# Second mixer's attention: two heads a step, three steps deep, by row and column halves

**Profiler page.** How to read it: one execution, slowest core, us unless ns; L and a number is a source line. 1 busy time by engine, 2 the same in 40 slices (tenths; PEclk the granted TensorE clock), 3 DMA queues, 4 the chain that set the end, 5 groups by cost and what they waited for, 6 DMA issues and landing times.

```text
span 2236.1 us, 33248 instructions
## 1 busy us (share of the span) xinstructions
PE 2174.6 (97%) x12389; PEld 1855.7 (83%) x12389; DVE 1557.3 (70%) x2794; ACT 1300.9 (58%) x2160; POOL 91.7 (4%) x52
## 2 busy tenths in 40 slices
PE   8999999999999999999999998999999999989998
PEld 7888988888888966888788887878887888978886
DVE  6777787677667464766776766667666766867765
ACT  6665766555555265655565566446555655566554
POOL 0001000000003210000000001100001000000001
PEclk9999999999999999999999998999999999999999
DMA  6553345554553431455455341135544554435552
GB/s 262 189 200 135 132 161 198 198 191 177 183 185 143 173 104 57 152 180 196 151 209 186 135 163 57 47 115 214 183 177 175 196 182 155 153 120 191 185 202 80
DMA packets 64954, 362.97 MB, mean 162 GB/s; under 512 B 7512, under 2 KB 8280, under 8 KB 32792
## 3 DMA queue, kind: packets, MB, share of 16 engines
q1 hardware_dynamic: 64368, 360.31, 44.5%
q10 hardware_dynamic: 296, 0.27, 0.0%
q0 software_dynamic: 128, 0.26, 0.0%
HBM read 359.77 MB, written 1.05 MB: 161 GB/s over the span
## 4 chain that ended last, share of the span: by engine, by line
PE 80%; DVE 12%; ACT 5%; issue 1%; DMA 0%; POOL 0%; DVEq 0%; ACTq 0%; SPq 0%; POOLq 0%
PE ps L202 78%; DVE WL L120 5%; ACT work L192 2%; PE ps L207 2%; DVE work L120 2%; ACT WH L192 2%; DVE work L131 1%; ACT XBt L192 1%; DVE XBt L131 1%; DVE small L131 1%; DVE small L120 1%; DVE work L125 0%; DVE small L127 0%; ACT L192 0%; DMA ring<-wts 0%
## 5 line engine op out<-in xcount | busy, mean ns | idle before, releaser
L202 PE MATMUL ps<-XBt,WH 128*128 128x512 f32 (+1 forms) x4208 | 1214.7, 355 | 16.5 <-DVE WL L120 6.7
L120 DVE TENSOR_TENSOR WL<-ring,WH 128x1024 fp32r<-128x1024 f32 x636 | 784.5, 1233 | 376.2 <-ACT WH L192 332.0
L192 ACT ACTIVATE WH<-ring 128x1024 fp32r<-128x1024 f32 x664 | 703.4, 1059 | 358.2 <-PE ps L202 298.1
L202 PE MATMUL ps<-XBt,WL 128*128 128x256 f32 x3384 | 896.6, 280 | 0.0
L202 PEld LDWEIGHTS ps<-XBt,WH 128*128 128x128 f32 x4208 | 730.6, 190 | 125.2 <-DVE XBt L131 13.5
L202 PEld LDWEIGHTS ps<-XBt,WL 128*128 128x128 f32 x3384 | 642.5, 190 | 26.2
L202 PE MATMUL ps<-WH,HHt 128*128 128x512 f32 x712 | 279.3, 392 | 0.2
L202 PE MATMUL ps<-WL,HHt 128*128 128x512 f32 x712 | 277.1, 389 | 0.0
L202 PE MATMUL ps<-WH,HLt 128*128 128x512 f32 x712 | 274.6, 389 | 0.0
L192 ACT ACTIVATE work<-ps 128x256 f32<-128x256 f32 (+5 forms) x450 | 184.3, 412 | 74.6 <-PE ps L202 37.2
L192 ACT ACTIVATE work<-work 128x256 f32<-128x256 f32 (+6 forms) x222 | 98.8, 445 | 181.2 <-DVE work L120 176.9
(11 more groups left out here) (134 smaller groups left out, 1206.3 us busy)
## 6 DMA issues: line engine op xcount, KB each, us to landing
ring<-wts SPq DMA_DIRECT2D x248, 1024.0 KB, 5.8
ring<-wts SPq DMA_DIRECT2D x179, 512.0 KB, 3.8
ring<-wts SPq DMA_DIRECT2D x1, 1152.0 KB, 5.1
ct<-cons SPq DMA_DIRECT2D x1, 1086.5 KB, 5.9
Xt<-x SPq DMA_DIRECT2D x4, 256.0 KB, 5.7
out<-Xt SPq DMA_DIRECT2D x4, 256.0 KB, 2.0
work<-wts SPq DMA_DIRECT2D x1, 512.0 KB, 4.6
ring<-wts SPq DMA_DIRECT2D x2, 256.0 KB, 2.7
```

The source lines that it names most:

```text
L120: self.done(self.e and self.e.tensor_tensor(out, a, b, op), inc)
L192: self.done(self.e and self.e.activation(out, a, f, **kw), inc)
L202: inst = self.e and self.e.matmul(out, l, r, start=start, stop=stop)
```

**Old kernel.**

- time, median of 3 (range): 2238.29 us (2236.08 to 2239.67)
- span of the profiled execution: 2236.1 us
- TensorE busy: 2174.6 us (97%)
- weight loads of TensorE: 1855.7 us (83%)
- VectorE busy: 1557.3 us (70%)
- ScalarE busy: 1300.9 us (58%)
- GpSimd busy: 91.7 us (4%)
- chain that ended last, by engine: PE 80%, DVE 12%, ACT 5%, issue 1%
- moved by DMA: 362.97 MB, mean 162 GB/s

**Reference program.**

```python
def nsa_mixer(xn, ...):                       # xn: 1 x 256 x 1024
    q, kc, vc, ks, vs, kw, vw, gates = split(xn @ w_in)
    q = q * dk ** -0.5                        # dk = 64, g = 4 groups, r = 4 heads each
    kc, vc = compress_blocks(kc, ...), compress_blocks(vc, ...)
    gates = sigmoid(gates + b_gate)
    p_cmp = masked_softmax(q . kc, cmp_end <= t)
    o_cmp = p_cmp @ vc
    o_slc = masked_softmax(q . k_sel, key_idx <= t) @ v_sel
    o_win = masked_softmax(q . k_win, win_mask) @ v_win
    out = gates[0] * o_cmp + gates[1] * o_slc + gates[2] * o_win
    return out @ w_out                        # 1024 x 1024
```

**Patch.** A step now handles one branch of two heads that share a result bank (16 steps), in `heads_pe`, `heads_act` and `heads_dve`, in place of `att_pe`, `att_act` and `att_dve`; other mixers still use those. Scores of step n, transposes of step n-2 and results of step n-3 are made in one step. The scores alternate between the heads, that is between rows 0 to 63 and 64 to 127 of the array; the results alternate between columns 0 to 63 and 64 to 127; the compressed product is one for both heads, with 128 columns instead of 64. On VectorE the inverse sum, the gate and the scaling are done for both heads at once, by tensor_tensor with broadcast operands. The output product's first half (quarters 0 and 1) has PSUM banks of its own and is added to X inside the loop; quarters 2 and 3 have theirs. The transposed probabilities and the scores of three steps are kept. The steps of the side work are set anew.

```diff
-            SM, PT, st = v3(buf(4 * 384), 4), v3(buf(2 * 384), 2), sm(32)
+            SM = buf(3 * 768).rearrange("p (k e c) -> p k e c", k=3, e=2)
+            PT, st = buf(2 * 768).rearrange("p (k e c) -> p k e c", k=2, e=2), v3(sm(36), 3)
+            gates = GT.rearrange("p i (g r b) -> p g i r b", g=4, r=4)
             w4 = raw("nsa_w2").rearrange("p (n m d) -> p n m d", n=2, m=2)
...
-            jobs = []
-            for s in range(16):
-                r, a, g = slice(64 * (s % 2), 64 * (s % 2) + 64), s // 8, s // 8 * 2 + s % 2
-                h = 4 * g + s // 2 % 4
-                for n in range(2):
-                    def compressed(P, o, s=s, a=a):
-                        P.wait_ge("nsa.pct1", "nsa.vc.e1", "nsa_v.1.e0", "nsa_v.1.e1")
-                        P.mm(o[:, 0:256], VC[0:120, s * 64:s * 64 + 64], PCT[0:120, a, :], True, False)
-                    jobs.append(dict(q=lambda i, s=s, r=r: QT[r, s // 2, hs(i)], k=KS[n][r, a, :], needs=("nsa_k0.0.e", "nsa_k1.0.e"),
-                                     vw=(), sc=lambda i: -0.125, mask=CAUS, gate=lambda i, h=h, n=n: GT[:, i, h * 3 + 1 + n:h * 3 + 2 + n],
-                                     v=lambda kt, g=g, n=n: VS[:, kt, n * 256 + g * 64:n * 256 + g * 64 + 64], ow=(),
-                                     bank=f"nsa.O{s // 2}", rows=r, open=s % 2 == 0 and n == 0,
-                                     pre=None if n else compressed, start=False, stop=n == 1,
-                                     fin=(OT[:, s // 2, :], f"nsa.ot{s // 2}") if s % 2 and n else None))
-            back = by_quarters(t, OT, ("nsa.ot1", "nsa.ot3", "nsa.ot5"), (16, 21, 30),
-                               ((19, 20, 21, 22), (23, 24, 25, 26), (32, 33, 34, 35)), 26)
...
+            def scores_pe(P, n):
+
+                m, b = n // 2, n % 2
+                for e in range(2):
+                    ps.take(f"nsa.s{n}{e}")
+                P.wait_ge("nsa_k0.0.e", "nsa_k1.0.e", *ps.free(f"nsa.s{n}0"), *ps.free(f"nsa.s{n}1"))
+                for i in range(2):
+                    for e in range(2):
+                        r, c = slice(64 * e, 64 * e + 64), slice(128 * i, 128 + 256 * i)
+                        P.mm(ps[f"nsa.s{n}{e}"][:, c], QT[r, m, hs(i)], KS[b][r, m // 4, 0:128 * (i + 1)], True, True,
+                             inc=f"nsa.s{n}{e}" if i else None)
+                for e in range(2):
+                    ps.give(f"nsa.s{n}{e}", f"nsa.mx{n}{e}")
+
+            def turn_pe(P, n):
+
+                for e in range(2):
+                    use = f"nsa.t{n}{e}"
+                    ps.take(use)
+                    P.wait_ge(f"nsa.p{n}", *ps.free(use))
+                    for b in range(3):
+                        P.tr(ps[use][:, hs(b)], SM[:, n % 3, e, hs(b)], IDN, inc=use if b == 2 else None)
+                    ps.give(use, f"nsa.pt{n}{e}")
+
+            def result_pe(P, n):
+
+                m, b = n // 2, n % 2
+                a, bank = m // 4, f"nsa.O{m}"
+                if not b:
+                    ps.take(bank)
+                    P.wait_ge("nsa.pct1", "nsa.vc.e1", "nsa_v.1.e0", "nsa_v.1.e1", *ps.free(bank))
+                    P.mm(ps[bank][:, 0:256], VC[0:120, m * 128:m * 128 + 128], PCT[0:120, a, :], True, False)
+                P.wait_ge(f"nsa.pt{n}0", f"nsa.pt{n}1")
+                for kt in range(2):
+                    for e in range(2):
+                        v = VS[:, kt, b * 256 + (2 * a + e) * 64:b * 256 + (2 * a + e) * 64 + 64]
+                        P.mm(ps[bank][64 * e:64 * e + 64, 128 * kt:256], v, PT[:, n % 2, e, 256 * kt:256 + 128 * kt], False,
+                             b == 1 and kt == 1, inc=f"nsa.o{n}" if kt and e else None)
+                if b:
+                    ps.give(bank, f"nsa.ot{m}")
+
+            def way_pe(P, q, n, i):
+
+                hf, piece = q // 2, f"nsa_w{n}.{q // 2}"
+                use = f"nsa.{'vw'[hf]}{n}{i}"
+                if q % 2 == 0:
+                    ps.take(use)
+                    P.wait_ge(*ps.free(use))
+                wh, wl = wide(piece)
+                P.wait_ge(f"{piece}:lo{q % 2}", f"nsa.yl{q}")
+                for j in (q % 2 * 2, q % 2 * 2 + 1):
+                    kt, ws = hf * 4 + j, slice(j * 512, j * 512 + 512)
+                    P.mm3(ps[use], XH[:, kt, hs(i)], XL[:, kt, hs(i)], wh[:, ws], wl[:, ws], j == 0, j == 3,
+                          inc=(piece if i else f"{piece}:i0") if j == 3 else None)
+                if q % 2:
+                    ps.give(use, f"nsa.{('xe', 'x')[hf]}{i}{n}")
+
+            def heads_pe(P):
+
+                for n in range(NP + 3):
+                    if n < NP:
+                        scores_pe(P, n)
+                    if 2 <= n < NP + 2:
+                        turn_pe(P, n - 2)
+                    if n >= 3:
+                        result_pe(P, n - 3)
+                    if n == 0:
+                        ps.take("nsa.ct")
+                        P.wait_ge("nsa.pc0", "nsa.pc1", *ps.free("nsa.ct"))
+                        for i in range(2):
+                            for a in range(2):
+                                P.tr(ps["nsa.ct"][0:120, a * 256 + i * 128:a * 256 + i * 128 + 128], PC[:, i, a * 120:a * 120 + 120], IDN,
+                                     inc="nsa.ct" if i and a else None)
+                        ps.give("nsa.ct", "nsa.pct1")
+                    if n < 2:
+                        values_pe(P, 1, n)
+                    if n in (9, 10):
+                        way_pe(P, 0, 0, n - 9)
+                    if n == 13:
+                        way_pe(P, 1, 0, 0)
+                        way_pe(P, 1, 0, 1)
+                    if n in (14, 15):
+                        way_pe(P, 0, 1, n - 14)
+                        way_pe(P, 1, 1, n - 14)
+                    if n in (17, 18):
+                        way_pe(P, 2, n - 17, 0)
+                        way_pe(P, 2, n - 17, 1)
+                for n in range(2):
                     for i in range(2):
-                        for a in range(2):
-                            P.tr(ps["nsa.ct"][0:120, a * 256 + i * 128:a * 256 + i * 128 + 128], PC[:, i, a * 120:a * 120 + 120], IDN,
-                                 inc="nsa.ct" if i and a else None)
-                    ps.give("nsa.ct", "nsa.pct1")
-                back[0](P, n)
-
-            def side_act(A, n):
-                if n == 2:
-                    A.wait_ge("nsa.ct")
-                    A.act(PCT[0:120, :, :], v3(ps["nsa.ct"][0:120, :], 2), ACT.Copy, inc="nsa.pct1")
-                if n in (2, 3):
-                    i = n - 2
-                    A.wait_ge("nsa_v.1" if i else "nsa_v.1:i0")
-                    A.act(VS[:, i, :], ps[f"nsa_v.1/{i}"], ACT.Copy, scale=n_r[:, i:i + 1], inc=f"nsa_v.1.e{i}")
-                if n in (5, 7):
-                    hi(A, ahead("nsa_v.1"), (n // 7,))
-                back[1](A, n)
-
-            def side_dve(V, n):
-                if n == 6:
-                    lo(V, ahead("nsa_v.1"))
-                back[2](V, n)
+                        if n and i and t in follow:
+                            follow[t].pe(P, 0)
+                        way_pe(P, 3, n, i)
+
+            def heads_act(A):
+
+                for n in range(NP + 3):
+                    if n < NP:
+                        c = st[:, n % 3, :]
+                        for e in range(2):
+                            s = SM[:, n % 3, e, :]
+                            A.wait_ge(f"nsa.mx{n}{e}")
+                            for i in range(2):
+                                k, o = 2 * e + i, slice(128 * i, 128 + 256 * i)
+                                A.act(s[:, o], s[:, o], ACT.Exp, scale=-1.0, bias=c[:, k:k + 1], accum_out=c[:, 4 + k:5 + k],
+                                      inc=f"nsa.ex{n}" if e and i else None, back=2)
+                    m = n - 2
+                    for e in range(2) if 0 <= m < NP else ():
+                        A.wait_ge(f"nsa.t{m}{e}")
+                        if m >= 2:
+                            A.wait_ge(f"nsa.o{m - 2}")
+                        A.act(PT[:, m % 2, e, :], ps[f"nsa.t{m}{e}"][:, 0:384], ACT.Copy, inc=f"nsa.pt{m}{e}", back=2)
+                    m = n - 3
+                    if m >= 0 and m % 2:
+                        A.wait_ge(f"nsa.o{m}")
+                        A.act(OT[:, m // 2, :], ps[f"nsa.O{m // 2}"][:, 0:256], ACT.Copy, inc=f"nsa.ot{m // 2}", back=2)
+                    if n == 0:
+                        A.wait_ge("nsa.ct")
+                        A.act(PCT[0:120, :, :], v3(ps["nsa.ct"][0:120, :], 2), ACT.Copy, inc="nsa.pct1")
+                    if n in (1, 2):
+                        A.wait_ge("nsa_v.1" if n == 2 else "nsa_v.1:i0")
+                        A.act(VS[:, n - 1, :], ps[f"nsa_v.1/{n - 1}"], ACT.Copy, scale=n_r[:, n - 1:n], inc=f"nsa_v.1.e{n - 1}")
+                    if n in (3, 4):
+                        hi(A, ahead("nsa_v.1"), (n - 3,))
```

(99 more changed lines are left out.)

**Forecast.** TensorE was taken to bound the attention stage, then ScalarE at about 3.4 us a quiet step: 1.25 us less over 16 steps, 20 us, with some 2 us of costs; 2220 us, 18 less than 2238.29, range 2211 to 2230.

**Outcome.** Faster: a run takes 1.2% less time than it did.

The changed kernel took 2213.34 us (median of 4 runs, 2210.84 to 2215.11), the kernel before 2238.98 us (median of 4, 2236.08 to 2242.73); the ratio is 0.9881, with a 95% interval of 0.9864 to 0.9898. The forecast was 2220 us in a range of 2211 to 2230.

A forecast was written before the change was run, and what follows sets the result against it.

The forecast's parts named there:

- TensorE as what bounds the stretch before: Second mixer's 32 softmax attentions, about 795 to 896 us: TensorE sets the pace, 4.67 us for one head's two attentions.
- Row halves overlap: Scores of two heads alternating between the array's row halves: two attentions' scores fall from 1.7 to about 0.8 us.
- Column halves overlap: Results alternating column halves mostly overlap, 1.6 to about 0.9 us, with no trace evidence; otherwise about 12 us of gain remain.
- TensorE's need of 2.9 us a step: After shorter scores, results, compressed products and fewer turns between kinds of product, TensorE needs about 2.9 us a step.
- The merged compressed product: One compressed product for two heads in the attention steps halves 0.44 us of TensorE work.
- The quiet step bound by ScalarE at 3.4 us: Steps without output products or weight splits become ScalarE-bound at about 3.4 us, its exponentials and copies unchanged: 1.25 us less.
- Twenty us over 16 steps: Attention stage: 1.25 us less a step gives 20 us over 16 steps.
- Something given back: Sums added in two parts and the deeper drain of the attention pipeline cost some 2 us.
- The clock as the way to the other side: Emptier TensorE granted 0.50 clock for half the stage: products some 30 us longer, kernel about 2250 us; slower overall 0.04.

**Why the direction and the range were right and the size was too small.**

The main cause of the 25.6 us is that the array's halves work at the same time. Once both heads' products stand next to each other, eight score instructions spread over 0.93 us where four of one head took 0.92, and eight result instructions take 0.80 us as four did. With the two heads' scores and results kept apart by transposes, and all else of the change kept, the kernel took 2251.14 us instead of 2213.34, and a step needed 4.24 us of TensorE, 4.46 with its share of a compressed product, instead of 2.85. Corrected for 47.8 us in which that kernel ran at half the clock (21.7 us of loss, by a head's 3.88 us there against 2.12), the stretch of the attentions took 102.9 us instead of 83.4: 19.5 of the 26.7 us by which the change shortened it (110.1 before). Of the other 7.2 us the merged compressed product explains 2.25, as measured alone in the kernel before; how the rest divides among the pairing's fewer VectorE operations, the merged transposes and the new order of the side work was not measured.

Point by point:

- TensorE as what bounds the stretch before: right in the main. It was busy 107.05 of 110.13 us there. Not all of its work that is taken away comes back as time: of 3.3 us less for the merged compressed product alone, the stretch became 2.25 us shorter.
- Row halves overlap, taken from the later index scores (32 instructions in 3.00 us): right, 0.86 us for two heads to the next kind of product where about 0.8 was forecast. With only the scores apart the kernel took 2223.76 us, 10.4 more.
- Column halves overlap, assumed without a row: right, 0.80 us where 0.9 was assumed; as nothing showed it beforehand, this was a guess that came true. With only the results apart the kernel took 2222.58 us, 9.2 more. The kernel before, measured beside it, took 2238.05 us, so 15.5 us of gain remained without this overlap, where the forecast said about 12.
- TensorE's need of 2.9 us a step: nearly right, 5.34 us busy in two quiet steps. The savings that the forecast lists (0.9, 0.7, 0.22 and 0.3 us off 4.67) leave 2.55, not 2.9; what it puts in their place (0.8 us for scores, 0.9 for results, 0.22 for the compressed product), with the six transposes at 0.48 us for three, adds up to 2.9. Nothing hung on it, since the forecast took ScalarE's larger number as the bound.
- The merged compressed product: its share was sized at 0.22 us a step, 3.5 us in all. Made alone in the kernel before, it gave a ratio of 0.9998 (0.9988 to 1.0007) and 2.25 us in the stretch.
- The quiet step bound by ScalarE at 3.4 us: this is the term that was mis-sized. A quiet step takes 2.85 us, and ScalarE was busy 5.55 us in two of them, 2.8 a step with half of a split of results. The 3.4 came from ScalarE's busy time over 16 us of the kernel before (11.63 us), which holds a split of results (0.63 us) and two copies of finished results besides; two attentions alone had 2.95 us busy in 4.67. And "the same in number and size" did not mean the same busy time: in the stretch the same 189 instructions kept ScalarE busy 61.15 us instead of 66.94. A copy of transposed probabilities took 0.49 us where it stood alone, and two in a row took 0.85. ScalarE as the kind of bound is borne out where it could be read: with two thirds of the transposes left out, two such steps still took 2.92 and 2.77 us, ScalarE busy 5.66 of 5.69. It is not shown for the other steps: in two that carry a weight split each, TensorE was busy 5.45 of 5.57 us and ScalarE 5.41, and with ScalarE's copies cut by 4.4 us in the stretch the kernel took 2215.74 us, not less than 2213.34. With VectorE's order changed for an earlier handoff it took 2214.53.
- Twenty us over 16 steps: the 0.55 us a step that the bound was too high would be 8.8 us over 16 steps, about the 7.6 by which the forecast was short (18 against 25.6). That the two are so close is in part luck: of the 19 passes of the loop seven carry output products and two the products for the values, and there TensorE has work of its own and ScalarE's number does not apply.
- Something given back, some 2 us for sums added in two parts and a deeper drain: these two were not measured alone. TensorE's work in the stretch fell by 32.3 us and the time by 26.7; its idle time rose from 3.1 to 8.7 us. Of the 8.7 us, 2.5 lie in the filling of the pipeline (gaps of 1.14 and 1.34 us before 809.6 us), 2.0 in its draining (before 863.95) and 2.9 around a weight split on VectorE that met one on GpSimd (gaps of 1.33 and 1.60 us before 819.90 and 823.22). The last is a cost that the forecast did not have and that the kernel before did not pay: there none of VectorE's weight splits in the stretch took longer than 1.23 us, here one took 3.33, and its step took 5.52 us instead of 2.85. The Trainium skill has the rule in general, that tiling speeds up TensorE and not the reading of PSUM (TensorEngine Tiling (Array Packing), PSUM Bottleneck); this case agrees, as TensorE's busy time in the stretch fell by 32.3 us and that of ScalarE, which makes the copies out of PSUM, by 5.8, and in two quiet steps of 5.58 us together ScalarE is busy 5.55 us.
- The clock as the way to the other side: it did not happen in the changed kernel, where the stretch ran at 1.00. The row that the forecast named for it, 770 to 775 us of the kernel before at 0.50, does not show an emptier TensorE: the engine was busy 5.00 of 5 us there, and 10.00 of 10 before it. But the loss is real in this stage: the kernel with the two heads apart was granted 0.50 for 47.8 us there, cost 21.7 us by it, and so ended slower than the kernel before. Its clock fell at about 810 us, behind gaps of 0.35 and 1.34 us in TensorE's work, and stayed down for 47.8 us in which the engine was never idle. In the other kernels too every fall inside the stretch came less than 2 us behind a gap of 1.17 us or more. In the kernel before no gap there was longer than 0.66 us. Yet the changed kernel had the same gaps of 1.14 and 1.34 us, and one of 2.02, and kept the full clock. So a gap went ahead of each fall in the stretch and did not suffice for one; what else decides stays open.

**What to carry to other kernels.**

Products that fill only 64 rows or 64 columns of the array should be issued next to the same product of a partner that fills the other half, with no product of another shape between them (2213.34 against 2251.14 us here, in float32); their order inside the pair did not matter here (83.51 against 83.44 us). The gain ends where the other engines' work per pair begins, so size that bound from the instructions of one step, not from a busy share that holds side work, and expect several engines close together there. Look in the new order for splits on VectorE and GpSimd that meet: one such meeting cost a step 2.7 us here (5.52 against 2.85). When a variant is slower than its work explains, look at the granted clock before anything else.

**What the runs showed of the hardware that was not expected.**

- The clock can stay down while TensorE is never idle: 48.00 us busy of 48, granted 0.50, in the kernel with the two heads apart. It had fallen behind gaps of 0.35 and 1.34 us. The same head took 3.88 us instead of 2.12 there, 1.83 times as long and not twice.
- The variants with less ScalarE or TensorE work had 6.8 us at the half clock in the profiled stretch where the changed kernel had none, worth up to 3.1 us. A saving of 2 us can be smaller than what the clock takes.
- ScalarE's instructions take less time one behind the other than alone: the same 189 in the stretch took 61.15 us instead of 66.94. Two copies of 384 columns out of PSUM in a row took 0.85 us in the changed kernel (826.25 us), and one alone 0.49 us in the kernel before (827.98 us).
- A weight split on VectorE (128x1024, two inputs in SBUF) that met the same operation on GpSimd took 3.33 us, against 1.23 us alone. GpSimd began first, by 0.1 us. The timeline of the changed kernel:

```profile
817.33 2.35 POOL L120 TENSOR_TENSOR WL<-ring,WH 128x1024 fp32r<-128x1024 f32 x1 [16.61 <-ACT WH L192]
817.43 3.33 DVE L120 TENSOR_TENSOR WL<-ring,WH 128x1024 fp32r<-128x1024 f32 x1
```

  VectorE ends 1.1 us after GpSimd (817.33 + 2.35 = 819.68, and 820.76), so it seems to have done its work only once GpSimd was through and the next step's minima waited behind it. The Trainium skill calls the port pair that the two engines share an "exclusive lock", held for a whole instruction (SBUF — State Buffer, SBUF: two separate sides); this row agrees with it: VectorE needed 2.10 us more than the 1.23 it takes alone.
